# Hymba decode step on one core: the order of the attention units, from tile after tile to two alternating streams

## The chip, the cores and the metric

The kernel is one launch on one core of a Trainium2 chip. It is written engine by engine: TensorE (PE), VectorE (DVE), ScalarE (ACT), GpSimd (POOL) and SyncE (SP) each run their own list of instructions in order and wait for one another on semaphores. The metric is the device time of one execution in microseconds (us); the median of several runs counts. A lower time is better.

## What is computed

One layer of a hybrid decoder, for a prompt of 1024 tokens and for 8 sample tokens with 4096 cached positions each. Both pass through an input projection, native sparse attention (NSA, 8 heads, 2 key/value heads) beside an S5 state-space group, an output projection, cross-attention into 256 memory tokens and a SwiGLU network. The change touches the NSA of the prompt. It has three branches, whose outputs are summed under gates:

```
o_c, p = cmp_attention(q, blocks, qpos, table)        # compressed: blocks of 32 tokens
idx, valid = select_blocks(p, qpos)                    # up to 16 of 64-token blocks
o_s = ... sel_attention(qc, kv, ic, vc, pc, table)     # selected
o_w = window_prompt(q, kvw, table)                     # window of 512 tokens
return combine_branches(gates, o_c, o_s, o_w)
```

For 1024 prompt tokens there are 16 blocks of 64, so the selected branch takes every block up to the query's own: plain causal attention. In the sample's NSA the compressed branch runs over all cached rows, and its scores pick 16 blocks that are gathered from the paged cache.

## The kernel before, in words

The prompt is cut into 8 query tiles of 128 tokens. Attention goes by units `(i, h, br, k0, nk)`: tile i, head h, branch br, first key k0, number of keys nk. A tile has 17 units: one compressed unit (br 0) for all heads together, then for each head a selected unit (br 1) over 128(i+1) keys and a window unit (br 2) over 128(i+1) keys, at most 640. `attention_units` (line 82) lists the 136 units, tile 0 first. With "blocks" of 128 keys the selected units of one head have 36 over all tiles, the window units 30, so eight heads have 528.

Each engine runs its own loop over the places a in this list, with AHEAD = 2:

- PE (line 989): at place a the scores of unit a into PSUM (two matmuls for each piece of up to 512 keys, against the low and the high part of the keys, `kL` and `kH`), then the transposes of the weights of unit a-2, then the product with the values of unit a-3.
- DVE (line 2483): at place a it clips the sum of unit a-2's weights, adds the bias to the scores of unit a and takes their minimum (line 2532, one custom instruction; window units of tiles 4 to 7 need two, lines 2528 and 2532), then reads out the product of unit a-3 and adds it to the tile's output (line 2561).
- ACT (line 1778): at place a the Exp of unit a (it waits for DVE's reduce), then the copy of unit a-2's transposed weights from PSUM to the buffer `PT` (it waits for PE's transposes), from which PE takes them for the product.

All PSUM slots rotate in one planned order (`psum_plan`). The scaled queries of a head (`qS`, 4 buffers) are made two heads ahead by ACT (`queries_hi`, line 1768) and DVE (`queries_lo`, line 2473).

The sample's compressed branch is worked into the same loops by place, not by tile (lines 96 to 100):

```
LINE_AT = {SUMS_AT + 3 * n: n for n in range(4 * DB)}
BETWEEN = {a + 1: [("sT", n)] for a, n in LINE_AT.items()}
```

At places 2, 5, 8, ..., 95 one of 32 gathered cache lines is taken: DVE weights it at the end of place a (`weigh_line`, one 128x2048 product), PE sums it by 16 accumulating transposes at the end of place a+1 (line 757), DVE adds the result at place a+2 (`add_line`). POOL gathers line n+1 meanwhile into three buffers (line 1482). Eight small projections follow at places 99 to 113, and at places 122, 124, 127 and 130 the scores, the block selection and the indices of the sample's selected blocks ("sc", "sps", "scT", "sov", "ix1", "ix2"). Once "ix2" is read, POOL gathers the selected rows (line 1531). After the attention comes the tail: the S5 group's gating product, then transposes of the gathered rows among others. SP starts the gating weights when the scores of the last unit are done (line 721).

Of the kernel before, what the change touches and what calls it, by code (L numbers as in the profile page):

```python
# [16 lines left out]
P = 128  # L17
# [61 lines left out]
    return (i * P, P) if i < NT else (T, DB)  # L79


def attention_units():

    out = []
    for i in range(NT):
        out.append((i, 0, 0, 0, 4 * (i + 1)))
        for h in range(NH):
            out.append((i, h, 1, 0, P * (i + 1)))
            k0 = max(0, i - 4) * P
            out.append((i, h, 2, k0, P * (i + 1) - k0))  # L90
    return out

# [32 lines left out]
TAIL += [("gT", n) for n in range(8, 2 * DB)]  # L127

KV_AT = {4: 1, 8: 2, 13: 3, 18: 5, 22: 6, 26: 7}


def unit_number(i, h, br):
    return i * (2 * NH + 1) + (2 * h + br if br else 0)


LAG = 3
# [100 lines left out]
def hymba_step(nc, x_prompt, x_sample, cache_kv_cmp, cache_kv_sel, cache_kv_win, state_ssm_re, state_ssm_im,  # L237
# [4 lines left out]
               s_kv_cmp, s_kv_sel, s_kv_win, s_ssm_re, s_ssm_im):  # L242
    U = psum_plan()
    AT = attention_units()
    ctx = ExitStack()
    with ctx:
        def sb(name, shape, dt=F32):
# [491 lines left out]
        def _(pe):  # L739
# [249 lines left out]
            for a in range(n_at + AHEAD + 1):  # L989
                if a < n_at:  # L990
                    i, h, br, k0, nk = AT[a]
                    lo = 64 * (h % 2)
                    s = open_(("SC", a))
                    if br == 0:

                        for h in range(NH):
                            lo, c = 64 * (h % 2), 512 * (h % 2) + h // 2 * CB
                            ins = mm(s[:, c:c + nk], qT[lo:lo + 64, h // 2, i * P:(i + 1) * P],
                                     kcT[lo:lo + 64, h // GQ, 0:nk])
                    else:  # L1000

                        n = (br - 1) * NKV + h // GQ
                        if a == 1:
                            pe.wait_ge(k_lo, 1)
                        u = i * NH + h
                        if br == 1:
                            pe.wait_ge(q_lo, u + 1)
                        for c in range(0, nk, 512):
                            w = min(512, nk - c)
                            mm(s[:, c:c + w], qS[:, u % QS], kL[:, n, k0 + c:k0 + c + w], True, False)  # L1010
                            ins = mm(s[:, c:c + w], qS[:, u % QS], kH[:, n, k0 + c:k0 + c + w], False, True)
                    ins.then_inc(filled, 1)
                t = a - AHEAD
                if 0 <= t < n_at:
                    nk = AT[t][4]
                    pe.wait_ge(exp_ready, t + 1)
                    s = open_(("TR", t))
                    if AT[t][2] == 0:
                        for h in range(NH):
                            c = (h % 2 * 4 + h // 2) * nk  # L1020
                            ins = tr(s[0:nk, h * P:(h + 1) * P], Pm[:, t % NPM, c:c + nk])
                    else:
                        for c in range(0, nk, P):
                            ins = tr(s[:, c:c + P], Pm[:, t % NPM, c:c + P])
                    ins.then_inc(filled, 1)
                t -= 1
                if t >= 0:
                    i, h, br, k0, nk = AT[t]
                    g = h // GQ
                    read_out(pe, ("TR", t))  # L1030
                    s = open_(("PV", t))
                    if br == 0:
                        for h in range(NH):
                            g = h // GQ
                            ins = mm(s[:, h * HD:(h + 1) * HD], PT[0:nk, t % 2, h * P:(h + 1) * P],
                                     vc[0:nk, g * HD:(g + 1) * HD])
                    else:
                        tiles, c = nk // P, (br - 1) * P + g * HD
                        for n in range(tiles):
                            ins = mm(s[:, 0:HD], PT[:, t % 2, n * P:(n + 1) * P], vkeep[:, k0 // P + n, c:c + HD],  # L1040
                                     n == 0, n == tiles - 1)
                    ins.then_inc(filled, 1)
                for key in BETWEEN.get(a, []):
                    compressed_branch(key)
# [540 lines left out]
        def _(act):  # L1585
# [181 lines left out]
            n_at = len(AT)  # L1767
            def queries_hi(u):

                i, h = u // NH, u % NH  # L1770
                lo = 64 * (h % 2)
                if u >= QS:
                    full(act, ("SC", unit_number((u - QS) // NH, (u - QS) % NH, 2)))
                f(qS[lo:lo + 64, u % QS], qT[lo:lo + 64, h // 2, i * P:(i + 1) * P]).then_inc(q_hi, 1)

            for u in range(2):
# [1 line left out]
            for a in range(n_at + AHEAD + 1):  # L1778
                if a < n_at:
                    i, h, br, _, nk = AT[a]  # L1780
                    if br == 1 and i * NH + h + 2 < NT * NH:
                        queries_hi(i * NH + h + 2)
                if a < n_at and br == 0:
                    act.wait_ge(c_raw, i + 1)
                    f(Pm[:, a % NPM, 0:NH * nk], Pm[:, a % NPM, 0:NH * nk], ACT.Exp, scale=SC).then_inc(exp_ready, 1)
                elif a < n_at:

                    r = a % 8 + (40 if br == 2 and i >= 4 else 0)
                    read_out(act, ("SC", a))
                    f(Pm[:, a % NPM, 0:nk], Pm[:, a % NPM, 0:nk], ACT.Exp, bias=st[:, r:r + 1], scale=-1.0,  # L1790
                      accum_out=st[:, 16 + a % 8:17 + a % 8]).then_inc(exp_ready, 1)
                t = a - AHEAD
                if 0 <= t < n_at:
                    key, nk = ("TR", t), AT[t][4]
                    full(act, key)
                    if t >= 2:
                        full(act, ("PV", t - 2))
                    rows, w = (nk, NH * P) if AT[t][2] == 0 else (P, nk)
                    free(f(PT[0:rows, t % 2, 0:w], slot(key)[0:rows, 0:w]), key)
                for key in BETWEEN.get(a, []):  # L1800
                    compressed_branch(key)
# [292 lines left out]
        def _(dve):  # L2094
# [377 lines left out]
            n_at = len(AT)  # L2472
            def queries_lo(u):

                i, h = u // NH, u % NH
                lo = 64 * (h % 2)
                dve.wait_ge(q_hi, u + 1)
                tt(qS[64 - lo:128 - lo, u % QS], qT[lo:lo + 64, h // 2, i * P:(i + 1) * P], qS[lo:lo + 64, u % QS],
                   ALU.subtract).then_inc(q_lo, 1)
# [3 lines left out]
            for a in range(n_at + AHEAD + 1):  # L2483
                if a < n_at:
                    i, h, br = AT[a][0:3]
                    if br == 1 and i * NH + h + 2 < NT * NH:
                        queries_lo(i * NH + h + 2)
                t = a - AHEAD - 1
                if t + 1 >= 0 and t + 1 < n_at:
                    rn = (t + 1) % 8  # L2490
# [53 lines left out]
                if t >= 0:  # L2544
# [11 lines left out]
                                slot(key)[:, 0:NH * HD].rearrange("p (h d) -> p h d", h=NH),  # L2556
                                bcast(cst[:, 2], [P, NH, HD])), key)
                    else:
                        read_out(dve, ("PV", unit_number(i, h, br - 1)))
                        dve.wait_ge(dve_gate, t + 1)  # L2560
                        free(v.scalar_tensor_tensor(o, p_, w, o, ALU.mult, ALU.add), key)
                if t + 1 >= 0 and t + 1 < n_at:
# [375 lines left out]
```

## Time and profile before

| what | value |
|---|---|
| time, median of 3 runs | 2157.81 us (2154.43 to 2159.86) |
| time of the profiled execution | 2150.13 us |
| its span, from the first to the last instruction | 2148.3 us |
| mean granted clock of PE | 0.936 |
| busy share of PE, DVE, ACT, POOL | 91%, 45%, 29%, 7% |
| chain that ended last | PE 43%, DVE 3%, ACT 1% of the span |

The span lies inside the execution's time; the 1.8 us between them are start and end. Busy times of PE are modelled at their ends, so a busy PE is not PE at its peak. The granted clock is a mean over a stretch: PE runs at one of two levels, 1.2 and 2.4 GHz, and 1.00 is all of the stretch at the higher. The attention begins at about 423 us with the first scores of place 1 and ends at 870.4 us with DVE's last sum; it is a fifth of the span.

### The profile page before, as it was taken

Reading aid. Unit: us, or ns where it says so; the run is one execution under the profiler, and the core shown is the slowest. Engines: PE = TensorE matmul, PEld = TensorE weight load, DVE = VectorE, ACT = ScalarE, POOL = GpSimd, SP = SyncE. Lnnn points to the kernel's source line nnn. Section 1 sums busy time; section 2 is a strip of 40 time slices with the busy share of each in tenths; the row PEclk is TensorE's granted clock in tenths of the full one; section 3 lists DMA queues with packets and bytes.
Section 4 is the critical chain, followed back from the end, with each engine's and each line's share of the span. In section 5 each row is a group of like instructions: output and inputs, shape, how many; then the busy total and the mean of one; then the engine's idle time right before and its main releaser. Section 6 shows DMA issues by size and latency. Waiting matters only on the chain. (4 is left out here: it accounts for less than half of the span.)

```text
span 2148.3 us, 29286 instructions
## 1 busy us (share of the span) xinstructions
PE 1956.2 (91%) x11780; PEld 1697.0 (79%) x11780; DVE 971.5 (45%) x2337; ACT 623.4 (29%) x1228; POOL 142.1 (7%) x211
## 2 busy tenths in 40 slices
PE   6799899777899998868999889989999999999996
PEld 5486555376788887656996667989999999999996
DVE  6937962656777654405223355333131323232225
ACT  4022111423444554523224236311111111111122
POOL 2000011211110000120000220000000000000000
PEclk9899999768999998966998999999999999999997
DMA  6050030333333001970311211112021111111102
GB/s 167 21 169 11 25 113 0 130 116 115 124 124 122 2 1 38 229 165 30 119 59 59 99 49 30 30 59 59 30 60 40 50 40 57 33 56 42 50 21 79
DMA packets 126845, 151.77 MB, mean 71 GB/s; under 512 B 12896, under 2 KB 110352, under 8 KB 120536
## 3 DMA queue, kind: packets, MB, share of 16 engines
q1 hardware_dynamic: 110648, 72.33, 11.5%
q0 software_dynamic: 14336, 72.24, 11.0%
q10 hardware_dynamic: 1728, 5.34, 0.7%
q8 instruction: 95, 1.56, 0.3%
q14 instruction: 38, 0.31, 0.0%
HBM read 141.75 MB, written 12.32 MB: 72 GB/s over the span
## 5 line engine op out<-in xcount | busy, mean ns | idle before, releaser
L749 PE MATMUL PS<-A 128*128 128x64 f32 (+14 forms) x3568 | 679.0, 351 | 32.2 <-issue 15.4
L749 PEld LDWEIGHTS PS<-A 128*128 128x128 f32 (+4 forms) x3568 | 489.3, 191 | 206.6 <-issue 87.8
L1590 ACT ACTIVATE A<-PS 128x256 f32<-128x256 f32 (+17 forms) x371 | 194.8, 541 | 389.6 <-PE PS L749 345.9
L753 PE MATMUL PS<-ident,A 128*128 128x128 f32 (+6 forms) x1462 | 226.5, 298 | 87.4 <-ACT A L1590 29.2
L753 PEld LDWEIGHTS PS<-ident,A 128*128 128x128 f32 (+6 forms) x1462 | 179.8, 149 | 121.5 <-issue 23.8
L2099 DVE TENSOR_TENSOR A<-A 128x16 f32<-128x16 f32 (+14 forms) x285 | 214.9, 762 | 108.2 <-ACTq L1910 58.6
L749 PE MATMUL PS<-hH,wL 128*128 128x384 f32 (+1 forms) x1056 | 226.4, 320 | 1.2 <-DVE hL L2099 1.2
L749 PE MATMUL PS<-hH,wH 128*128 128x384 f32 (+1 forms) x1056 | 226.1, 319 | 0.0
L749 PE MATMUL PS<-hL,wH 128*128 128x384 f32 (+1 forms) x1056 | 225.7, 319 | 0.0
L1590 ACT ACTIVATE A<-A,st 128x640 f32<-128x640 f32 (+9 forms) x149 | 116.8, 784 | 225.5 <-DVE st L2532 215.0
L2099 DVE TENSOR_TENSOR wL<-wRaw,wH 128x1024 fp32r<-128x1024 f32 (+2 forms) x76 | 82.2, 1082 | 205.7 <-ACT wH L1590 205.6
L749 PEld LDWEIGHTS PS<-hH,wL 128*128 128x128 f32 x1056 | 171.2, 188 | 2.6 <-issue 1.3
L749 PEld LDWEIGHTS PS<-hH,wH 128*128 128x128 f32 x1056 | 171.8, 188 | 0.0
L749 PEld LDWEIGHTS PS<-hL,wH 128*128 128x128 f32 x1056 | 171.1, 188 | 0.0
L2099 DVE TENSOR_TENSOR A<-A,PS 128x768 f32<-128x768 f32 (+2 forms) x136 | 82.4, 640 | 118.2 <-PE PS L749 115.5
L1590 ACT ACTIVATE wH<-wRaw 128x1024 fp32r<-128x1024 f32 (+2 forms) x76 | 71.7, 943 | 189.4 <-PE PS L749 189.4
L749 PE MATMUL PS<-gH,wL 128*128 128x384 f32 x528 | 114.2, 325 | 8.0 <-DVE A L2904 5.0
L749 PE MATMUL PS<-gH,wH 128*128 128x384 f32 x528 | 111.5, 319 | 0.0
L749 PE MATMUL PS<-gL,wH 128*128 128x384 f32 x528 | 111.3, 319 | 0.0
L2099 DVE TENSOR_TENSOR gRaw<-gRaw,PS 128x768 f32<-128x768 f32 (+1 forms) x44 | 28.5, 688 | 177.4 <-PE PS L749 177.4
L757 PE MATMUL PS<-ident,A 128*128 128x128 f32 x512 | 80.5, 324 | 22.4 <-DVE A L2099 22.4
L749 PEld LDWEIGHTS PS<-gH,wL 128*128 128x128 f32 x528 | 85.2, 189 | 13.9 <-issue 13.9
(280 smaller groups left out, 1929.4 us busy)
## 6 DMA issues: line engine op xcount, KB each, us to landing
wRaw<-in_ffn_wi SPq DMA_DIRECT2D x44, 512.0 KB, 3.8
wRaw<-in_ffn_wo SPq DMA_DIRECT2D x28, 384.0 KB, 3.0
A<-in_cache_mem_kv POOLq DMA_DIRECT2D x16, 512.0 KB, 3.9
A<-in_x_prompt SPq DMA_DIRECT2D x8, 512.0 KB, 7.2
A<-in_w_in SPq DMA_DIRECT2D x8, 512.0 KB, 9.5
A<-in_xkv SPq DMA_DIRECT2D x8, 512.0 KB, 3.9
A<-bias_by_distance POOLq DMA_DIRECT2D x8, 512.0 KB, 3.8
A<-out SPq DMA_DIRECT2D x16, 256.0 KB, 5.3
```

What stands on the lines that cost most here:

```text
L749: return nc.tensor.matmul(out, lhsT=lhsT, rhs=rhs, start=start, stop=stop, skip_group_check=True)
L753: return nc.tensor.transpose(out, in_, ident[b:b + n, b:b + n])
L757: return nc.tensor.matmul(out, lhsT=in_, rhs=ident[:, :], is_transpose=True, start=start, stop=stop, skip_group_check=True)
L1590: return a_.activation(out, in_, func, **kw)
L2099: return v.tensor_tensor(out, a, b, op)
```

## The change

`attention_units` makes two streams of the same units. The long one goes through tiles 7, 6, 5 and 4, the short one through tiles 0, 1, 2 and 3, with the order inside a tile as before. The list begins with four long units (APART = 4); then one short and one long unit alternate, and four short units of tile 3 close it. So tile 7 goes with 0, 6 with 1, 5 with 2 and 4 with 3. Whatever was found by arithmetic on i and h (the place of a unit, the number of a head in the query buffers, the count of compressed units) is now looked up in the list. What hangs on places (lines, projections, selection) keeps its place numbers. No instruction is added, removed or resized.

```
+APART = 4
 def attention_units():
-    out = []
-    for i in range(NT):
-        out.append((i, 0, 0, 0, 4 * (i + 1)))
-        for h in range(NH):
-            out.append((i, h, 1, 0, P * (i + 1)))
-            k0 = max(0, i - 4) * P
-            out.append((i, h, 2, k0, P * (i + 1) - k0))
+    long = [u for i in range(NT - 1, NT // 2 - 1, -1) for u in tile_units(i)]
+    short = [u for i in range(NT // 2) for u in tile_units(i)]
+    out = long[:APART]
+    for n, unit in enumerate(short):
+        out += [unit] + long[APART + n:APART + n + 1]
     return out
...
+def unit_places():
+    units = {u[0:3]: a for a, u in enumerate(attention_units())}
+    heads = [u[0:2] for u in attention_units() if u[2] == 1]
+    compressed = [u[0] for u in attention_units() if u[2] == 0]
+    return units, heads, compressed
...
-                        u = i * NH + h
+                        u = HEADS.index((i, h))
...
-                    full(act, ("SC", unit_number((u - QS) // NH, (u - QS) % NH, 2)))
+                    full(act, ("SC", PLACE[HEADS[u - QS] + (2,)]))
...
-                    act.wait_ge(c_raw, i + 1)
+                    act.wait_ge(c_raw, COMPRESSED.index(i) + 1)
...
-                        read_out(dve, ("PV", unit_number(i, h, br - 1)))
+                        read_out(dve, ("PV", PLACE[(i, h if br == 2 else 0, br - 1)]))
```

On PE around one cache line in the first tile of the list. `kL,qS` and `kH,qS` are scores, `ident,A` (L753, L769) transposes of weights, a bare `A` the value product, and L757 or L773 with x16 the line's transposes. Before, in tile 0:

```order
L757 MATMUL PS<-ident,A 128x128 x16
L749 MATMUL PS<-kL,qS 128x128
L749 MATMUL PS<-kH,qS 128x128
L753 MATMUL PS<-ident,A 128x128
L749 MATMUL PS<-A 128x64
```

Now, tiles 7 and 0 in turn:

```order
L765 MATMUL PS<-kL,qS 128x128
L765 MATMUL PS<-kH,qS 128x128
L769 MATMUL PS<-ident,A 128x128
L765 MATMUL PS<-A 128x64 x5
L773 MATMUL PS<-ident,A 128x128 x16
L765 MATMUL PS<-kL,qS 128x512
L765 MATMUL PS<-kH,qS 128x512
L765 MATMUL PS<-kL,qS 128x128
L765 MATMUL PS<-kH,qS 128x128
L769 MATMUL PS<-ident,A 128x128 x8
L765 MATMUL PS<-A 128x64
```

Before, the same five rows follow three times to a line. Now the product of a long unit (x5, a window unit of tile 7) follows the short transposes, and this line's 16 transposes stand between it and the next long scores; the line after it falls behind a short product.

On ACT in tile 7, an Exp is `A,st<-A,st` and the copy of transposed weights `A<-PS`. Before:

```order
L1590 ACTIVATE A,st<-A,st 128x1024
L1590 ACTIVATE A<-PS 128x1024
L1590 ACTIVATE A,st<-A,st 128x640
L1590 ACTIVATE A<-PS 128x640
L1590 ACTIVATE qS<-A 64x128
```

Now:

```order
L1606 ACTIVATE A,st<-A,st 128x1024
L1606 ACTIVATE A<-PS 128x640
L1606 ACTIVATE A,st<-A,st 128x128
L1606 ACTIVATE A<-PS 128x128
L1606 ACTIVATE A,st<-A,st 128x640
L1606 ACTIVATE A<-PS 128x1024
L1606 ACTIVATE qS<-A 64x128
```

The Exp of a unit still stands ahead of the copy of the unit two places back, which is now the previous one of its own stream; between two long units stand the Exp and the copy of a short one.

## Rows read from the trace of the kernel before

**Rows 1.** The page, busy time of each engine: us, share, instructions.

```profile
PE 1956.2 (91%) x11780; PEld 1697.0 (79%) x11780; DVE 971.5 (45%) x2337; ACT 623.4 (29%) x1228; POOL 142.1 (7%) x211
```

**Rows 2.** By stretch: us, busy PE, PEld, DVE, ACT, POOL (instructions), clock, DMA, GB/s.

```profile
423.00:472.50 49.50, 38.30 (x198) 34.43 (x198) 28.72 (x126) 15.33 (x59) 4.79 (x5) 0.64 0.28 92
472.50:526.90 54.40, 41.15 (x256) 37.21 (x256) 32.96 (x127) 16.99 (x58) 7.65 (x8) 0.78 0.38 123
526.90:576.00 49.10, 42.19 (x298) 37.25 (x299) 35.77 (x128) 20.34 (x58) 6.62 (x7) 0.92 0.40 137
...
627.40:684.30 56.90, 54.01 (x435) 49.76 (x433) 42.22 (x143) 27.27 (x59) 7.62 (x8) 1.00 0.34 109
```

**Rows 3.** Timeline of tile 7, one ring: start, us, engine, line, what, [idle, releaser].

```profile
851.72 0.48 PE L749 MATMUL PS<-kL,qS 128*128 128x512 f32 x1
...
852.93 1.23 DVE L2532 CUSTOM_DVE_ANT_0 A<-PS,A 128x1024 f32<-128x1024 f32 x1 [0.57 <-PE PS L749]
...
854.20 1.15 ACT L1590 ACTIVATE A<-A,st 128x1024 f32<-128x1024 f32 x1 [2.65 <-DVE st L2532]
...
855.35 1.00 ACT L1590 ACTIVATE A<-PS 128x1024 f32<-128x1024 f32 x1
...
856.50 1.97 PE L749 MATMUL PS<-A 128*128 128x64 f32 x16 [0.41 <-ACT A L1590]
...
858.28 0.47 PE L749 MATMUL PS<-kL,qS 128*128 128x512 f32 x1
```

**Rows 4.** Timeline, two 896-key Exps of tile 6 and one 640-key window unit.

```profile
783.39 1.04 ACT L1590 ACTIVATE A<-A,st 128x896 f32<-128x896 f32 x1 [1.69 <-DVE st L2532]
...
789.29 1.04 ACT L1590 ACTIVATE A<-A,st 128x896 f32<-128x896 f32 x1 [1.54 <-DVE st L2532]
...
854.64 0.48 PE L749 MATMUL PS<-kL,qS 128*128 128x512 f32 x1
...
856.69 0.83 ACT L1590 ACTIVATE A<-A,st 128x640 f32<-128x640 f32 x1 [0.33 <-DVE st L2532]
...
857.51 0.68 ACT L1590 ACTIVATE A<-PS 128x640 f32<-128x640 f32 x1
...
860.16 1.23 PE L749 MATMUL PS<-A 128*128 128x64 f32 x10
...
861.19 0.48 PE L749 MATMUL PS<-kL,qS 128*128 128x512 f32 x1
```

**Rows 5.** Timeline, the compressed unit of tile 7.

```profile
793.05 1.08 PE L749 MATMUL PS<-kcT,A 64*128 64x32 f32 x16
...
796.06 0.42 ACT L1590 ACTIVATE A<-A 128x256 f32<-128x256 f32 x1 [2.77 <-DVE A L2099]
...
804.21 1.99 PE L749 MATMUL PS<-vc,A 32*128 32x64 f32 x16
```

**Rows 6.** Timeline, one cache line in tile 4.

```profile
657.36 0.48 PE L749 MATMUL PS<-kL,qS 128*128 128x512 f32 x1
...
657.86 2.28 DVE L2099 TENSOR_TENSOR A<-A 128x2048 f32<-128x2048 f32 x1
...
660.20 1.97 PE L757 MATMUL PS<-ident,A 128*128 128x128 f32 x16
...
661.92 0.47 PE L749 MATMUL PS<-kL,qS 128*128 128x512 f32 x1
```

**Rows 7.** Timeline, Exps ahead of and behind the sample's steps.

```profile
813.52 1.15 ACT L1590 ACTIVATE A<-A,st 128x1024 f32<-128x1024 f32 x1 [1.72 <-DVE st L2532]
...
839.64 1.15 ACT L1590 ACTIVATE A<-A,st 128x1024 f32<-128x1024 f32 x1 [2.86 <-DVE st L2532]
```

**Rows 8.** Timeline, a cache line in tile 0.

```profile
432.32 3.32 PE L757 MATMUL PS<-ident,A 128*128 128x128 f32 x16
```

**Rows 9.** Timeline, the first gather of selected rows and the last sum.

```profile
848.73 0.99 POOL L1531 DMA_INDIRECT A<-in_cache_kv_sel,line  x1 [155.72 <-DVEq L2467]
...
870.40 0.28 DVE L2561 SCALAR_TENSOR_TENSOR A<-PS,st,A 128x64 f32<-128x64 f32 x1 [0.77 <-PE PS L749]
```

More of the change, by code:

```diff
@@ L79, in token_tile, with tile_units @@
     return (i * P, P) if i < NT else (T, DB)
-def attention_units():
-    out = []
-    for i in range(NT):
-        out.append((i, 0, 0, 0, 4 * (i + 1)))
-        for h in range(NH):
-            out.append((i, h, 1, 0, P * (i + 1)))
-            k0 = max(0, i - 4) * P
-            out.append((i, h, 2, k0, P * (i + 1) - k0))
-    return out
+def tile_units(i):
+    out = [(i, 0, 0, 0, 4 * (i + 1))]
+    for h in range(NH):
+        out.append((i, h, 1, 0, P * (i + 1)))
+        k0 = max(0, i - 4) * P
+        out.append((i, h, 2, k0, P * (i + 1) - k0))
+    return out
+APART = 4
+def attention_units():
+    long = [u for i in range(NT - 1, NT // 2 - 1, -1) for u in tile_units(i)]
[3 more added lines that the diff above has]
+        out += [unit] + long[APART + n:APART + n + 1]
+    return out
+def unit_places():
[3 more added lines that the diff above has]
+    return units, heads, compressed
 SUMS_AT = 2
@@ L129 @@
 KV_AT = {4: 1, 8: 2, 13: 3, 18: 5, 22: 6, 26: 7}
-def unit_number(i, h, br):
-    return i * (2 * NH + 1) + (2 * h + br if br else 0)
 LAG = 3
@@ L244, in hymba_step @@
     AT = attention_units()
+    PLACE, HEADS, COMPRESSED = unit_places()
     ctx = ExitStack()
@@ L1768, in queries_hi @@
             def queries_hi(u):
-                i, h = u // NH, u % NH
+                i, h = HEADS[u]
                 lo = 64 * (h % 2)
                 if u >= QS:
-                    full(act, ("SC", unit_number((u - QS) // NH, (u - QS) % NH, 2)))
+                    full(act, ("SC", PLACE[HEADS[u - QS] + (2,)]))
                 f(qS[lo:lo + 64, u % QS], qT[lo:lo + 64, h // 2, i * P:(i + 1) * P]).then_inc(q_hi, 1)
@@ L1780, in _ @@
                     i, h, br, _, nk = AT[a]
-                    if br == 1 and i * NH + h + 2 < NT * NH:
-                        queries_hi(i * NH + h + 2)
+                    if br == 1 and HEADS.index((i, h)) + 2 < NT * NH:
+                        queries_hi(HEADS.index((i, h)) + 2)
                 if a < n_at and br == 0:
-                    act.wait_ge(c_raw, i + 1)
+                    act.wait_ge(c_raw, COMPRESSED.index(i) + 1)
                     f(Pm[:, a % NPM, 0:NH * nk], Pm[:, a % NPM, 0:NH * nk], ACT.Exp, scale=SC).then_inc(exp_ready, 1)
@@ L2473, in queries_lo @@
             def queries_lo(u):
-                i, h = u // NH, u % NH
+                i, h = HEADS[u]
                 lo = 64 * (h % 2)
@@ L2485, in _ @@
                     i, h, br = AT[a][0:3]
-                    if br == 1 and i * NH + h + 2 < NT * NH:
-                        queries_lo(i * NH + h + 2)
+                    if br == 1 and HEADS.index((i, h)) + 2 < NT * NH:
+                        queries_lo(HEADS.index((i, h)) + 2)
                 t = a - AHEAD - 1
```

## Prediction

> **What bounds the kernel now.** I read the page first: TensorE (PE) counts as busy for 91% of the span [rows 1], so an idle engine elsewhere is worth nothing by itself. The page's line groups put the attention into helper lines that other stages share, so the next view is the busy time by stretch, cut at the first Exp of each query tile [rows 2]. There the attention has two regimes. Tile 4 takes 56.9 us with PE busy for 54.0 at the full clock. Tile 0, with a fifth of its keys, takes 49.5 us, PE busy for 38.3, at a granted clock of 0.64; tile 1 has 0.78 and tile 2 0.92. Short tiles are bound by something that hardly depends on the number of keys. Mixing them with long tiles is the obvious cure, so the question is what ends the wait inside a mixed stretch.
>
> The timeline of the last tile answers for the long units. Follow one 1024-key unit a [rows 3]: its scores begin on PE at 851.72, VectorE (DVE) reduces them from 852.93, ScalarE (ACT) takes the Exp from 854.20, then ACT copies the transposed weights of unit a-2 from 855.35, PE's value product of a-2 starts at 856.50 after 0.41 us idle, released by that copy, and only behind it, at 858.28, stand the scores of unit a+2. That is a ring over four in-order queues, 6.56 us for every second unit, and PE sits at its end. PE's work for two units nearly fills the ring in tile 7 (0.41 idle), so the ring doesn't show as a loss there. It becomes the bound as soon as the unit between is short.
>
> **The ring by size.** 1024 keys: 6.56. 896 keys: 5.90, from Exp to Exp [rows 4]. So 0.66 for 128 keys, and by that step about 5.2 for 768 and 4.5 for 640. A 640-key window unit has two reduces: 2.05 from scores to Exp, 0.82 for the Exp, 0.83 for copy and hand-over (0.68 and the 0.15 seen at 856.50), 1.03 of value product [rows 3, 4], in all 4.73.
>
> **The change part by part.**
>
> *The list.* No instruction is added or removed; every unit keeps its shapes. In PE's new rows in the section on the change, long and short units alternate on PE. As a short unit stands between a and a+2, the ring of the long stream is unchanged: same scores, reduce, Exp, copy, product. The short unit's transposes, products, Exp and copy fit in the time that PE and ACT wait in it: PE's work is (6.56 - 0.41) / 13 = 0.47 for 128 keys (13 blocks in tile 7's two units). For tiles 4 and 3, the closest fit, that is 1.9 us for the short unit and some 0.55 for the long transposes, in 2.7 to 2.9 between the end of the long scores and the product. So the sum goes by the long stream, not by PE. It has eight heads: 8 x (6.56 + 5.90 + 5.2 + 4.5) + 32 x 4.73 = 328.7, less one window ring at the start, where four long units stand together: **324**.
>
> *Compressed units.* Three of tiles 6, 5 and 4 stand in the long stream: 3.0 from scores to Exp, 793.05 to 796.06 [rows 5], 0.3 of Exp, 1.15 copy, 1.92 product (804.21 and the next matmul at 806.13, so 1.9 of the 1.99), 6.4 each: **19**. The four of the short stream lie in the ring's waits: **2**.
>
> *The last four units* are short ones of tile 3, two rings of 3.9 by the 0.66 step: **8**.
>
> *The cache lines.* All 32 keep their unit numbers (every third from 2 to 95), so they now fall on long and short units in turn. Behind a long unit the 16 transposes stand between its stream's value product and the next long scores, as PE's new rows show: 1.72, 660.20 to 661.92 [rows 6], goes wholly into the ring, 16 times 27.5. Behind a short unit, DVE's 2.28 us weighting starts once the long product is read and ends 2.8 after the long scores began (657.36 to 657.86 + 2.28); the reduce would have started 0.9 (640 keys) to 1.2 (1024) after them. So 1.6 to 1.9, with the query subtraction up to 2.2: I take 1.85, 15 times 28. Its transposes hide behind the Exp and copy that follow. With the one at the start: **58**. Bounds: nothing for the 15 that DVE might hide (-28), and 3.4 each, what a line adds to three units of 384 keys in tile 2 at full clock, for all (+43).
>
> *The sample's steps* at units 122 to 130 take DVE and PE away from the units. From 813.52 to 839.64 pass 26.1 us for two rings of 6.56 [rows 7]: 13 lost. The same instructions now meet shorter units: **13**, bounds 8 to 16.
>
> *The clock.* At half clock 16 transposes took 3.32 [rows 8], at full clock 1.97 [rows 6], 1.7 times. PE's part of a head in tiles 7 and 0 (scores and products, 1.0 + 1.78 and 0.7 + 1.03, and two thirds of a line's 1.72) grows by 4 us of 13.8 there, 30%. The changed stretch waits on PE more than tile 2 did and less than tile 1; between their 0.92 and 0.78 I take 0.85, that is 2.4 GHz for 70% and 1.2 for 30% of 110 us: **10**. Bounds: 3 (only the start) and 37 (below).
>
> *Queues beside.* The query copies go by the new list of heads: a copy for two heads on waits for the scores of a unit two places back instead of three, long done. SP starts the next weights after the scores of the last unit, now 9 us before the end [rows 4, 9], then some 6; the gating product that needs them starts after. POOL's gather of selected rows starts when the index step of unit 130 is read: now at 848.73 [rows 9], 22 us before the last sum at 870.40. Behind it will stand one long unit and four of tile 3, some 13 us. Up to 9 us of cover go; the first gating product takes PE before these rows are needed, and I give back **2**, with 0 and 9 as bounds.
>
> *Sum.* From 424, where the stream starts: 324 + 19 + 2 + 8 + 58 + 13 + 10 = 434, so the attention ends at 858 instead of 870.4, and with 2 given back the kernel gains 10. The profiled execution took 2150.1, so 2140 for it; the median of the three runs is 7.7 above it, and 10 below the median is **2148**. About 0.3%, 6.5 us, is what a measurement here tells from no change.
>
> *A rule and the row.* Rows 2 show two regimes with different limits. The Trainium skill, Perfetto Trace Analysis, section "Optimization Strategy", says that where the most contended engine changes over time, interleaving the regimes may improve performance. By the rule, long units would fill PE's waits in short ones, and the result would be the first rival's. By rows 3 the wait is a ring that the long unit carries with it, and the sum stays at 10 us.
>
> **The rivals.**
>
> 1. *PE becomes the bound.* Work at full clock: 0.47 per 128 keys times 528 blocks is 250, 8 x 4 for compressed units, 32 x 1.72 for lines: 337. By the same count tile 4 (80 blocks, 5.3 lines) has 51 us of work in 56.9, 90%; 337 at 90% is 375, with the sample's 13 an end at 812: 58 faster, 2100. For it: PE is next to full in tiles 4 to 6. Against: in-order ACT puts Exp a ahead of copy a-2, which the change leaves, as ACT's rows show.
>
> 2. *Slower: the clock stays down.* One mechanism: in tiles 7/0 and 6/1 PE waits in each ring, and the clock is granted as in tiles 0 and 1, mean 0.71, at half for 58%. Then 58% of 30% of 110 and of 105 us, 37 instead of 10: 27 more, 17 slower, **2175**. With the clock alike in both pairs the gain is gone at a mean of 0.84, and 6.5 us are lost at 0.79. For it: tiles 0 and 1. Against: the long products keep PE at work for longer pieces than any unit there. The Trainium skill, TensorE: Matmul & The Clock Gate, section "HAM oscillation", warns that matmul groups parted by repeated waits run at half rate, which speaks against the change and for this rival.
>
> 3. *No change:* lines at 2.2 each instead of 1.85, or the whole 9 us of gather cover lost: 2155 to 2160. The order tables exclude that the list is not in effect.
>
> **How the numbers follow.** Forecast 0.45, with 3 to 20 gained as its own range; rival 1 0.1; rival 2 0.2; rival 3 0.25. Faster by over 0.3%: 0.38 of the forecast, rival 1, 0.02 of rival 3: 0.5. Slower: rival 2 and 0.03 of rival 3: 0.23. Within: 0.27. The range ends at 26 below the forecast, where all short-line costs vanish, and at rival 2, 2176; rival 1 and the outer part of rival 2 are left out.
>
> **What would show it.** Right: Exps of 1024-key units about 6.6 us apart with a 128-key unit between, over 8 with a line; PE idle ahead of the long product, released by ACT's copy; the stretch of tiles 7 and 0 about 120 us; the last sum near 858. Wrong: PE without waits there, or long Exps 5 us apart (rival 1), a clock under 0.8 in the first 220 us (rival 2), or DVE waiting for the gathers after the attention (rival 3).

## The result and the profile after

The changed kernel takes 2178.25 us (median of 4, 2173.36 to 2184.68) beside 2158.84 for the kernel before on the same chip: a ratio of 1.0114, 95% interval [1.0088, 1.0140]. It is slower by about 25 us by the ratio (19 by the medians), where 10 faster was forecast; 2178 lies just above the range. The two profiled executions, 2173.4 and 2150.1, differ by 23.2.

Nothing moved between engines. The page's first part, as [rows 1]:

```profile
PE 1957.5 (90%) x11780; PEld 1696.5 (78%) x11780; DVE 972.7 (45%) x2337; ACT 623.0 (29%) x1228; POOL 142.0 (7%) x211
```

The whole difference lies in the attention. From here on its length is taken from the first compressed Exp to the end of DVE's last sum: 445.2 us before (425.46 to 870.68), 467.7 after (425.37 to 893.07), so 22.5 of the 23.2 are there. The view by stretch, cut at the compressed Exps of tiles 7, 6, 5 and 4, so one row for each pair of tiles (columns as in [rows 2]):

```profile
425.37:537.40 112.03, 93.77 (x664) 85.84 (x663) 68.33 (x239) 43.16 (x104) 11.55 (x12) 0.88 0.27 91
537.40:657.99 120.59, 97.27 (x724) 89.33 (x724) 75.52 (x270) 47.06 (x116) 12.33 (x13) 0.94 0.31 108
657.99:772.95 114.96, 100.23 (x754) 92.28 (x754) 77.18 (x270) 49.11 (x116) 9.52 (x10) 0.93 0.23 79
772.95:893.07 120.12, 106.28 (x713) 94.77 (x711) 61.30 (x296) 58.84 (x147) 4.71 (x6) 0.86 0.11 25
```

PE idles 14 to 23 us in every pair, where tile 4 alone had 3 idle of 57 [rows 2]. Over the whole attention, before and now:

```profile
425.46:870.69 445.23, 395.53 (x2852) 360.94 (x2853) 281.81 (x1071) 199.16 (x483) 38.10 (x41) 0.90 0.26 84
425.37:893.07 467.70, 397.54 (x2850) 362.22 (x2849) 282.33 (x1071) 198.17 (x483) 38.11 (x41) 0.90 0.23 76
```

So the loss is idle time of PE, 70.2 us instead of 49.7; its busy time and its mean granted clock stayed. What it waits for is in the view of waits, PE's rows within the attention (us in total, times, longest). First the kernel before:

```profile
PE PS L757 <- DVE A L2099: 22.4, 24, 3.1
...
PE PS L749 <- ACT A L1590: 11.8, 25, 1.4
PE PS L753 <- ACT A L1590: 6.2, 14, 0.8
```

The changed kernel (line numbers are 16 higher: 765 for 749, 769 for 753, 773 for 757, 1606 for 1590, 2115 for 2099, 2548 for 2532, 2577 for 2561):

```profile
PE PS L765 <- ACT A L1606: 31.7, 41, 1.6
PE PS L769 <- ACT A L1606: 15.4, 19, 1.5
...
PE PS L773 <- DVE A L2115: 10.3, 12, 1.1
```

PE's wait for the line work halved (22.4 to 10.3); its wait for ACT went from 18.0 to 47.1. The timeline of the changed kernel shows the second (start, us, engine, line, what, [idle, releaser]): a ring of tiles 7/0, two of tiles 4/3, and the end.

```profile
501.64 0.83 ACT L1606 ACTIVATE A<-A,st 128x640 f32<-128x640 f32 x1 [4.59 <-DVE st L2548]
...
502.47 1.00 ACT L1606 ACTIVATE A<-PS 128x1024 f32<-128x1024 f32 x1
...
503.62 0.30 PE L769 MATMUL PS<-ident,A 128*128 128x128 f32 x1 [0.88 <-ACT A L1606]
503.76 1.96 PE L765 MATMUL PS<-A 128*128 128x64 f32 x16
505.52 0.48 PE L765 MATMUL PS<-kL,qS 128*128 128x512 f32 x1
...
508.58 1.15 ACT L1606 ACTIVATE A<-A,st 128x1024 f32<-128x1024 f32 x1 [3.04 <-DVE st L2548]
...
825.53 0.83 ACT L1606 ACTIVATE A<-A,st 128x640 f32<-128x640 f32 x1 [1.28 <-DVE st L2548]
...
830.35 0.83 ACT L1606 ACTIVATE A<-A,st 128x640 f32<-128x640 f32 x1 [2.11 <-DVE st L2548]
...
833.11 0.48 PE L765 MATMUL PS<-kL,qS 128*128 128x512 f32 x1
...
834.01 0.58 ACT L1606 ACTIVATE A<-PS 128x512 f32<-128x512 f32 x1
834.49 0.30 ACT L1606 ACTIVATE qS<-A 64x128 fp32r<-64x128 f32 x1
...
834.82 0.29 DVE L2115 TENSOR_TENSOR qS<-A,qS 64x128 fp32r<-64x128 f32 x1 [1.13 <-ACT qS L1606]
...
835.21 0.81 DVE L2548 CUSTOM_DVE_ANT_0 A<-PS,A 128x640 f32<-128x640 f32 x1
...
836.07 0.83 ACT L1606 ACTIVATE A<-A,st 128x640 f32<-128x640 f32 x1 [1.28 <-DVE st L2548]
...
892.79 0.28 DVE L2577 SCALAR_TENSOR_TENSOR A<-PS,st,A 128x64 f32<-128x64 f32 x1 [0.60 <-PE PS L765]
...
896.76 5.44 PE L765 MATMUL PS<-A 128*128 128x384 f32 x9 [4.01 <-DMA A<-in_glu_w]
```

The first five rows are the ring of [rows 3]: Exp, copy of the unit two places back, product, scores. One thing is new: the short unit's transposes (503.62) wait for that copy too, 0.88 us, and stand directly ahead of the long product. That is so only behind a cache line or one of the sample's small projections. Each of these takes one of the four PSUM slots in turn (`psum_plan`), and the slot that comes up for the short transposes is then the one that the copy still reads. All 19 waits in the row "L769 <- ACT", 15.4 us, stand there: 14 behind a line, 5 behind a projection. In tiles 4/3 a second chain is tied to it. At 833.11 the scores of the 640-key unit begin, but their reduce starts only at 835.21: DVE stands before ACT's half of a query split (1.13 us), and that comes behind a copy in ACT's queue. The last two rows answer to [rows 9]: the end of the attention has become 22 us later, and the wait for the gating weights was 4.0 us.

### The profile page after: what moved, and what is told of

It reads as the page before. It is cut to its first block and busy times, and to the rows that moved or that the text cites. A ratio compares the mean times of both kernels' runs of the same rounds, so it can differ in the third digit from the quotient of the medians.

```text
span 2171.6 us, 29286 instructions
## 1 busy us (share of the span) xinstructions
PE 1957.5 (90%) x11780; PEld 1696.5 (78%) x11780; DVE 972.7 (45%) x2337; ACT 623.0 (29%) x1228; POOL 142.0 (7%) x211
## 5 line engine op out<-in xcount | busy, mean ns | idle before, releaser
L769 PE MATMUL PS<-ident,A 128*128 128x128 f32 (+7 forms) x1462 | 229.4, 301 | 95.9 <-ACT A L1606 36.0
L1606 ACT ACTIVATE A<-PS 128x640 f32<-128x640 f32 (+17 forms) x371 | 194.9, 542 | 388.9 <-PE PS L765 344.8
L769 PEld LDWEIGHTS PS<-ident,A 128*128 128x128 f32 (+7 forms) x1462 | 181.4, 151 | 131.4 <-ACT A L1606 29.7
L765 PE MATMUL PS<-gL,wH 128*128 128x384 f32 x528 | 111.4, 319 | 0.0
L2115 DVE TENSOR_TENSOR gRaw<-gRaw,PS 128x768 f32<-128x768 f32 (+1 forms) x44 | 28.6, 689 | 177.6 <-PE PS L765 177.6
L765 PE MATMUL PS<-kL,qS 128*128 128x512 f32 (+3 forms) x192 | 78.6, 409 | 18.1 <-DVE qS L2115 11.8
## 6 DMA issues: line engine op xcount, KB each, us to landing
A<-in_w_in SPq DMA_DIRECT2D x8, 512.0 KB, 10.3
```

Of the source, the lines that this page charges most:

```text
L765: return nc.tensor.matmul(out, lhsT=lhsT, rhs=rhs, start=start, stop=stop, skip_group_check=True)
L769: return nc.tensor.transpose(out, in_, ident[b:b + n, b:b + n])
L1606: return a_.activation(out, in_, func, **kw)
L2115: return v.tensor_tensor(out, a, b, op)
```

## The experiments

Three theories. **The ring:** with one long and one short unit in turn, every long unit sits on the same ring through ACT's queue. **VectorE and the lines:** weightings, query differences and reductions set the pace. **Order:** it is not the alternation but the places at which lines and sample steps now stand. A table of all runs follows behind them; "attention" there is one profiled execution each.

**e1 and e2: the copy first.** In ACT's loop the copy goes ahead of the Exp, on the changed list (e1) and on the list before (e2):

```diff
+                t = a - AHEAD
+                if 0 <= t < n_at:
+                    ... copy ("TR", t) into PT
                 if a < n_at and br == 0:
                     ... Exp
-                t = a - AHEAD
-                if 0 <= t < n_at:
-                    ... copy ("TR", t) into PT
```

> ScalarE's copy of the transposed probabilities of the unit two places back goes ahead of the exponential of the place's own unit; nothing else changes. In the changed kernel TensorE waits 47.1 us for ScalarE between 424 and 893 us (before: 18.0 us between 424 and 871). Theory 'queue order on ScalarE': these waits arise because the copy stands behind the exponential, so that every product waits for the exponential of two places later. Then TensorE's waits for ScalarE fall below 20 us and the time falls by 25 to 35 us, to 2143 to 2153. Rival 'VectorE': the reductions, sums, query differences and weightings set the pace and ScalarE only passes it on; then the waits move to other names and the time stays at 2170 to 2182. Rival 'slot': the copy still comes late because TensorE's transposes come late; then it gains under 10 us.

> The same swap in the kernel before. Theory 'queue order on ScalarE': the kernel before has little of this ring, 18.0 us of TensorE's waits, and gains at most that, 5 to 15 us, to 2144 to 2154. Rival 'VectorE': no change, 2155 to 2162. If it loses, the exponential that now waits for the transposes is what sets the pace, 2165 or more.

Measured: e1 2116.4, ratio to before 0.9824 [0.9783, 0.9865]; e2 2137.1, ratio 0.9913 [0.9878, 0.9948]. The attention is 60.5 us shorter than the changed kernel's, and 20.7 shorter in e2. PE's waits in the attention of e1:

```profile
PE PS L773 <- DVE A L2115: 19.5, 24, 1.6
...
PE PS L765 <- ACT A L1606: 1.4, 4, 0.5
PE PS L769 <- ACT A L1606: 0.3, 1, 0.3
```

The 47.1 us for ACT are down to 1.7, and the gain is larger than that sum and than any theory gave (25 to 35; in e2 5 to 15). The whole attention of e1 by the view of stretches says why:

```profile
426.38:833.57 407.19, 370.57 (x2850) 346.38 (x2849) 281.00 (x1071) 204.76 (x483) 38.05 (x41) 0.94 0.27 86
```

Of the 60.5 us, 33.5 are idle time of PE (70.2 to 36.6). The other 27.0 are busy time, for the same instructions, at a granted clock of 0.94 instead of 0.90. "VectorE" as the bound falls, and so does "slot" (under 10 us).

**e3: the query difference later.** On the changed kernel, DVE's `queries_lo` goes from the head of a place behind its reduce:

```diff
-                    if br == 1 and HEADS.index((i, h)) + 2 < NT * NH:
-                        queries_lo(HEADS.index((i, h)) + 2)
 ...
+                if a < n_at:
+                    i, h, br = AT[a][0:3]
+                    if br == 1 and HEADS.index((i, h)) + 2 < NT * NH:
+                        queries_lo(HEADS.index((i, h)) + 2)
                 if a - 2 in LINE_AT:
```

> VectorE's part of the query split goes from the head of a place to behind the place's reduction, so that the sum and the reduction do not stand behind ScalarE's part of it, which comes after ScalarE's copy. In the changed kernel VectorE waits 49.1 us for it (38 waits). Theory 'queue order on ScalarE' gives it a share of the rings only where the two streams are about equally long (tiles 4 and 3: about 1 us a head, 8 heads, and some of 5 and 2): 5 to 15 us, 2163 to 2173. Rival 'VectorE': it is the main cause, 20 us or more, under 2158. If nothing moves (2174 to 2182) the wait is covered in every ring.

Measured: 2165.6, ratio 1.0063 [1.0039, 1.0088]; attention 453.0, 14.7 less. DVE's wait for ACT's half falls from 49.1 to 8.8 us (24.4 with one wait of 15.6 that begins before the attention). It was a term of the ring that the forecast did not have, though not only in the tiles expected: by the compressed Exps, 5.9 us are saved in tiles 7/0, 5.8 in 5/2 and 6.1 in 4/3, and 3.1 lost in 6/1. In the profiled execution (2172.4 us) the end gave 12.7 of the 14.7 back: from the last sum to the end of the span 1291.3, in the changed kernel 1278.6.

**e4: tiles 7 to 0 in sequence.**

```diff
-    long = [u for i in range(NT - 1, NT // 2 - 1, -1) for u in tile_units(i)]
 ...
+    out = []
+    for i in range(NT - 1, -1, -1):
+        out += tile_units(i)
     return out
```

> The changed kernel with its list replaced by tiles 7, 6, ..., 0 one after the other, no alternation: it tells the two parts of the change apart. Theory 'alternation': the loss is the alternation's own, from rings that span two streams; in sequence the same units cost what they cost before, and the time is 2150 to 2165, with the line work now under the long tiles as the only gain and the sample steps over tile 0 as the only loss. Rival 'descending order': the loss comes from where the line work and the sample steps now stand (weightings and transposes ahead of long units, sample steps beside the last short ones); then the sequence is as slow as the changed kernel or slower, 2172 to 2190.

Measured: 2128.7, ratio 0.9888 [0.9847, 0.9929]; attention 410.9. Neither theory gave this: the descending order alone is a gain, 34.3 us of attention against the kernel before, and the alternation on top of it costs 56.8. Tiles 7 and 1 of e4 by stretch, then its whole attention:

```profile
424.56:489.16 64.60, 59.27 (x460) 54.74 (x460) 42.70 (x134) 31.27 (x57) 4.88 (x5) 0.96 0.24 82
764.88:794.38 29.50, 25.04 (x201) 22.00 (x199) 18.13 (x117) 18.76 (x71) 0.00 (x0) 1.00 0.00 1
...
424.56:835.48 410.92, 372.37 (x2850) 338.31 (x2849) 280.40 (x1070) 198.45 (x483) 38.17 (x41) 0.95 0.25 83
```

Tile 1 without lines takes 29.5 us at the full clock; with lines it took 54.4 at 0.78 [rows 2]. Of the 34.3 us against the kernel before, 23.2 are busy time of PE (395.5 to 372.4) at a clock of 0.95 instead of 0.90, and 11.1 are idle time.

**e5 and e6: combinations.** e5 is the list of e4 with the copy first, e6 the changed list with both edits of e1 and e3.

> Tiles 7 to 0 in sequence (as in e4) with ScalarE's copy ahead of its exponential (as in e1). Theory 'queue order on ScalarE': in e4 TensorE still waited 22 us for ScalarE; most of it goes from the attention, 10 to 20 us, and the time is 2110 to 2120 as far as the first gating product does not hang on its weights' transfer instead (11.5 us in e4, which would then grow). Rival 'TensorE is the bound in sequence': no change against e4, 2125 to 2132. If alternation is worth something once the ring is gone, this stays above e1's 2116.

> Edits of e1 and e3 together on the changed order. In e1 TensorE waits only 2 us for ScalarE, but VectorE still waits 46.8 us for ScalarE's part of the query split. Theory: that wait lies on the ring only while the copy stands behind the exponential; with the copy first it is covered, 2112 to 2119. Rival 'VectorE': the wait is a term of its own, another 5 to 14 us, 2102 to 2111.

Measured: e5 2100.5, ratio 0.9757 [0.9726, 0.9788], better than either theory and the fastest kernel that leaves nothing out; e6 2122.8, ratio 0.9852 [0.9809, 0.9896], the same as e1 within the intervals though above both ranges expected, so with the copy first the later query difference gains nothing. Tiles 7 and 0 of e5 by stretch (lines of code stand 2 lower there than in the changed kernel):

```profile
424.76:481.41 56.65, 56.59 (x462) 53.25 (x462) 42.73 (x134) 32.76 (x58) 4.79 (x5) 0.98 0.28 94
...
768.70:809.06 40.36, 32.78 (x151) 29.76 (x151) 22.96 (x145) 15.47 (x62) 4.70 (x6) 0.54 0.13 29
```

PE has no idle left in tile 7. The attention is 26.6 us shorter than in e4 and the time 28.2. One row of PE's waits in e5 belongs to the end of the attention:

```profile
PE PS L763 <- DMA A<-in_glu_w: 13.0, 1, 13.0
```

The first gating product waits for its weights, which SP starts when the last scores are done; in the changed kernel that was 4.0 us.

**e7 and e8: lines nearly free**, on the changed kernel and on the one before:

```diff
-                tt(r, r, posB...)
+                tt(r[:, 0:1], r[:, 0:1], posB...[:, 0:1])
 ...
-                        for r in range(ROWS):
+                        for r in range(1):
```

> Changed kernel, each line's weighting cut to the first of its 16 row halves and each line's 16 transposes to 2, so that the compressed sums of the sample branch are left out for the most part. The forecast gave the lines 58 us of the attention's 434. Theory 'ring': they cost about that, 45 to 60 us, and the ring with its exponential stays: 2118 to 2133. Rival 'lines': their cost was what the forecast had too low, since a weighting stands ahead of a long unit's reduction and its transposes ahead of the long scores: 75 us or more, under 2105.

> The same cut in the kernel before. If the lines cost it as much as the changed kernel (the two differ by 10 us at most), the loss of the changed kernel is not in the lines. By e4, where tiles 1 and 2 without lines took 29.5 and 44.1 us instead of 54.4 and 49.1, they cost the kernel before some 40 to 55 us: 2100 to 2117. Rival 'lines': under 25 us here, over 2130, against 75 or more in the changed kernel.

Measured: e7 2138.8, ratio 0.9935 [0.9902, 0.9968], attention 423.2; e8 2075.6, ratio 0.9643 [0.9611, 0.9675], attention 366.3. So the lines cost 78.9 us before and 44.5 after, neither of which was expected: the alternating list pays less for the lines and still loses. Without lines the two kernels are 56.9 us apart. The pairs of e7:

```profile
427.13:531.24 104.11, 89.34 (x524) 81.00 (x523) 49.22 (x239) 43.02 (x104) 11.49 (x12) 0.75 0.30 99
531.24:636.69 105.45, 89.44 (x570) 81.39 (x570) 54.75 (x270) 46.80 (x117) 12.38 (x13) 0.81 0.37 123
636.69:734.03 97.34, 84.48 (x600) 76.46 (x600) 55.84 (x270) 48.82 (x116) 9.58 (x10) 0.90 0.29 93
734.03:850.37 116.34, 101.75 (x713) 90.06 (x711) 61.23 (x296) 58.51 (x147) 4.70 (x6) 0.90 0.12 26
```

The clock fell with the transposes gone, from 0.88 to 0.75 and from 0.94 to 0.81 in the first two pairs, so I infer that 44.5 is what is left of a larger saving, and that 423.2 is longer than the rings would be at the clock of the changed kernel.

**e9 and e10: two long, two short.** A place is tied to the second place after it, so there are two rings, of the odd and of the even places. Two and two puts both kinds of unit on both.

```diff
-    for n, unit in enumerate(short):
-        out += [unit] + long[APART + n:APART + n + 1]
+    for n in range(0, len(short), 2):
+        out += short[n:n + 2] + long[APART + n:APART + n + 2]
```

> The changed list with two units of the long stream, then two of the short one, and so on; the order of operations on every engine as in the changed kernel, the exponential ahead of the copy. The ring links a place with the second place after it, so that there are two of them, one of the odd and one of the even places. One long, one short puts all long units on one ring; two and two puts long and short in turn on both, each with the mean of the two. Theory 'all long units on one ring': TensorE's waits for ScalarE fall from 47 us below 22, the attention shortens by 35 to 55 us, 2120 to 2143. Rival 'mixing as such' (query differences, slots of PSUM, line work on both sides, the clock): these are as they were, 2165 to 2182.

> The list of e9 with ScalarE's copy ahead of its exponential. Theory 'all long units on one ring': list and swap cure the same thing, so the swap gives much less here than the 62 us between the changed kernel and e1: 10 to 25, as in the kernel before (e2) and in sequence (e5), and the time is 2100 to 2118. If the swap gives 40 or more again, e9 left the ring in place and the theory falls.

Measured: e9 2148.9, ratio 0.9986 [0.9961, 1.0010], attention 432.1, 35.6 less than the changed kernel's by the list alone. PE's waits for ACT in e9:

```profile
PE PS L765 <- ACT A L1606: 11.9, 23, 0.7
...
PE PS L769 <- ACT A L1606: 6.8, 13, 1.1
```

That is 18.7, as in the kernel before. The whole attention of e9:

```profile
426.30:858.37 432.07, 384.29 (x2850) 351.44 (x2849) 281.02 (x1071) 199.04 (x483) 37.98 (x41) 0.93 0.25 82
```

Of the 35.6 us, 22.4 are idle time of PE and 13.2 busy time, at a clock of 0.93 instead of 0.90. The time is above the 2120 to 2143 expected; in the profiled executions the end gave back 13.6 us (from the last sum to the end of the span 1292.1, in the changed kernel 1278.6). e10: 2121.5, ratio 0.9858 [0.9836, 0.9881]; the swap now gives 28.6 us of attention, as in sequence (26.6), not 60.5. That is a little above the 10 to 25 expected, and the time lies above the 2100 to 2118; a swap worth 40 or more, which would have left the ring in place, is out.

**e11: lines later in the kernel before.**

```diff
-LINE_AT = {SUMS_AT + 3 * n: n for n in range(4 * DB)}
+LINE_AT = {34 + 2 * n: n for n in range(4 * DB)}
```

> The kernel before with its 32 lines at places 34, 36, ..., 96 (tiles 2 to 5) instead of 2, 5, ..., 95. From the kernel before and e8 a line costs 3.7 us in tile 0 (47.1 against 28.6 for five), 3.3 in tile 1, 2.5 in tile 2, 1.8 in tile 3, 1.7 in tile 4 and 1.5 in tile 5. With 8, 9, 8 and 7 lines in tiles 2 to 5 that is 60 us instead of 75. Theory 'cover': a line is cheap beside a long unit and dear beside a short one, and that is what e4 gains: 10 to 20 us, 2132 to 2145. Rival 'direction': e4 gains from long tiles first and short ones last; then nothing here, 2150 to 2160.

Measured: 2140.9, ratio 0.9944 [0.9923, 0.9965], 12 us less, as "cover" said. Where a line stands is worth something without any change of the list. The prices were too low, though: in the profiled executions the attention is only 7.1 us shorter (438.1 against 445.2), not 15. Tiles 3 and 4, with a line at every second place, take 66.4 and 66.3 us, 26 and 19 more than nearly without lines (e8, 40.5 and 46.9).

**e12: e5 with an earlier end.** The first gating weights go to another half of their slots, and the sample's steps stand sooner:

```diff
-                    full(sp, ("SC", len(AT) - 1))
+                    full(sp, ("SC", 4 * (2 * NH + 1) - 1))
+                c0 = 4 * P if first_glu <= it < first_glu + 4 else 0
 ...
-BETWEEN.update({122: ["sc"], 124: ["sps", "scT"], 127: ["sov", "ix1"], 130: ["ix2"]})
+BETWEEN.update({110: ["sc"], 112: ["sps", "scT"], 116: ["sov", "ix1"], 119: ["ix2"]})
```

> e5 with two edits for its end: the first gating weights go to the half of their slots that no unit of tiles 3 to 0 reads, and are loaded once tile 4 is scored; the sample's steps stand at places 99 to 119 instead of 99 to 130. In e5 from the attention's end to the program's end pass 1290 us, in the kernel before 1278, and 13.0 us of it is TensorE's wait for these weights. Theory: 12 to 25 us off e5's 2100, 2075 to 2088. Rival 'next wait': the selected rows or the window rows come as late as the weights did, 2095 to 2102.

Measured: 2101.3, ratio 0.9758 [0.9736, 0.9779]: nothing against e5. The 13.0 us wait is gone from PE's list, and the end still comes 1291 us after the last sum. Two of PE's rows of e12, and behind them the row of e5 that answers to the second:

```profile
844.84 7.42 PE L769 MATMUL PS<-ident,A 128*128 128x128 f32 x40 [3.14 <-DMA A<-out]
...
899.77 1.82 PE L769 MATMUL PS<-ident,A 121*64 121x121 f32 x8 [7.07 <-DMA A<-new_selected_row]
...
899.96 1.82 PE L767 MATMUL PS<-ident,A 121*64 121x121 f32 x8 [7.81 <-DMA A<-new_selected_row]
```

The rival holds: the window rows (3.14 us) are late next, and the selected rows, though their indices are ready sooner, are used at the same time as in e5. PE waited for them there already.

**e13 and e14: e1 and e5 without the lines**, with the cut of e7.

> e1 (alternating, copy first) with the line work cut as in e7: each weighting to the first of 16 row halves, each line's transposes from 16 to 2, so that most of the sample's compressed sums are left out. Theory 'lines': what keeps e1 24 us of attention behind e5 is that lines stand beside short units, so e13 and e14 come within 8 us of each other in the length of the attention. Rival 'mixing': 15 us or more stay between them. Granted clock: it fell from 0.90 to 0.84 in the attention of e7, where the lines' transposes were gone; if it falls here too, part of the gain is given back, in both orders. Numbers: attention of e13 355 to 370 us, time 2070 to 2085.

> e5 (tiles 7 to 0 in sequence, copy first) with the same cut. e5 pays about 51 us for its lines by the tiles of e4 against those of e8, so the attention falls from 385 to 335 to 350 us, time 2055 to 2068 as far as the end (first gating weights, selected rows) doesn't hold it up. Theory 'lines': within 8 us of e13's attention; rival 'mixing': 15 us or more below it.

Measured: e13 2056.3, ratio 0.9569 [0.9534, 0.9604], attention 342.2; e14 2035.7, ratio 0.9473 [0.9441, 0.9504], attention 321.1, both shorter than expected. They stay 21.1 apart, so what e1 lacks against e5 is the mixing, not the lines, which cost 65.0 and 63.2 there. The pair 4/3 of e13 ahead of the sample's steps, and from them to the end:

```profile
664.04:724.00 59.96, 59.89 (x476) 55.92 (x475) 36.82 (x183) 40.52 (x101) 0.00 (x0) 0.97 0.01 2
724.00:768.51 44.51, 40.16 (x239) 36.88 (x238) 23.99 (x114) 19.81 (x46) 4.68 (x6) 0.73 0.26 58
```

Tiles 7 and 4 of e14, in which PE has no idle left:

```profile
425.75:475.32 49.57, 49.57 (x392) 46.18 (x392) 33.29 (x134) 32.41 (x58) 4.97 (x5) 0.97 0.32 107
569.88:612.77 42.89, 42.89 (x360) 40.90 (x359) 30.83 (x143) 28.09 (x59) 5.74 (x6) 1.00 0.43 146
```

In e14 tiles 4 and 3 take 79.6 us and tile 0 with the sample's steps 37.8; in e13 the pair 4/3 with these steps takes 104.5. The other pairs take 237.7 in e13 and 241.5 in e14, there with tile 0 and the steps. With 13 us for the steps on both sides, 9 of the 21 us lie in the first three pairs and 12 in the last. But 13 is too little: by e13's Exps five rings with the steps take 39.9 us (716.88 to 756.77), where five like those just before (3.70 and 4.64 in turn) take 20.4. No run took the steps away, so what they cost in each place, and what the mixing costs apart from them, stays open.

What the runs add up to, attention in us:

| list | Exp first | copy first | Exp first, no lines | copy first, no lines |
|---|---|---|---|---|
| 0 to 7 in sequence | 445.2 (before) | 424.5 (e2) | 366.3 (e8) | |
| 7 to 0 in sequence | 410.9 (e4) | 384.3 (e5) | | 321.1 (e14) |
| one long, one short | 467.7 (after) | 407.2 (e1) | 423.2 (e7) | 342.2 (e13) |
| two long, two short | 432.1 (e9) | 403.5 (e10) | | |

Besides: e3 453.0, e6 409.5, e11 438.1, e12 385.3. From before to after: the descending order -34.3 (e4); mixing 21.2 (e4 to e9); all long units on one ring 35.6 (e9 to after). Sum +22.5. With the copy first the same three steps are -40.2 (e2 to e5), 19.1 (e5 to e10) and 3.7 (e10 to e1): of the three only the last hangs on the Exp that stands ahead of the copy.

## Why the prediction was wrong

**The mechanism was right, the ring sum was not.** The ring was the bound, as e1 and e9 show, and rival 1 (PE becomes the bound) failed for the reason given. But the step "the ring of the long stream is unchanged ... so the sum goes by the long stream", 324 us, was too low. By pairs, with 6.4 for each later compressed unit, 1.8 for each of 10, 11 and 11 lines, the 10 of clock in tiles 7/0, whose 110 us it was worked out from, and in the last pair 8 for the last units and 13 for the sample's steps:

| pair | rings | lines | clock | forecast | measured | e7, no lines |
|---|---|---|---|---|---|---|
| 7/0 | 85.6 | 18 | 10 | 113.6 | 112.0 | 104.1 |
| 6/1 | 91.4 | 20 | | 111.4 | 120.6 | 105.5 |
| 5/2 | 85.8 | 20 | | 105.8 | 115.0 | 97.3 |
| 4/3 | 101.2 | | | 101.2 | 120.1 | 116.3 |

Without lines the forecast has 374, e7 423.2: 49 too little in the rings, part of it the lower clock there. The lines came to 44.5, not 58: 13.5 too much. That tiles 7/0 come out is luck: without lines 95.6 against 104.1, and 18 for the lines against 7.9. The miss grows toward 4/3, where long and short are nearest in size.

**What was missing in it.** First, a term: the query split, 14.7 us (e3). I had called the query copies "long done", having looked only at the scores that they wait for, and not at DVE, which stands before them, nor at the copy ahead of them in ACT's queue.

Second, that "the short unit's transposes, products, Exp and copy fit". In time they do, and PE's price of 0.47 was right. In e13, where PE hardly waits in this pair, one head of tiles 4 and 3 (from one window Exp to the next, 703.73 to 712.24) takes 8.5 us, the work that the forecast had in a ring of 9.23:

```profile
703.73:712.24 8.51, 8.44 (x68) 7.71 (x68) 5.51 (x28) 6.34 (x15) 0.00 (x0) 1.00 0.00 0
```

But they do not fit in order: behind a line or a projection the short transposes stand ahead of the long product and wait for the same copy, through the PSUM slots. No run moved the slots, so what this costs is known only as PE's wait, 15.4 us.

Third, sizes in the pair 4/3. The Exps at 825.53 (selected), 830.35 (window) and 836.07 (selected) are 4.82 and 5.72 us apart, where the forecast had 4.73 and 4.5. The window ring came out; the selected one, in which DVE waits for the query split, is 1.2 longer. That makes 10.5 us for eight heads, of which e3 gave back 6.1 in this pair. The eight small projections, which now stand here, had no term: six rings from 777.69 to 814.43 take 36.7 us, six like the two shown would take 31.6 (the compressed unit of tile 3 is among them). And the sample's steps cost some 18, not 13: five rings with them, 836.07 to 879.67, take 43.6 us, five like those two 25.9. As an estimate from these rows that is 20 us, beside the 18.9 that were missing. How the 9.2 missing in each of 6/1 and 5/2 divide, no run shows.

Two slips changed nothing in the forecast: the upper bound of the lines is 51 above the 58, not 43 (32 lines at 3.4), and the compressed Exp takes 0.42 in [rows 5], not 0.3.

**The rivals.** Rival 2 named the right time, 2175, for a wrong reason: the clock was 0.88 and 0.94 in tiles 7/0 and 6/1, not 0.71. The Trainium skill, TensorE: Matmul & The Clock Gate, section "HAM oscillation", warns of half rate where waits part the matmuls; its case has longer waits, for DMA. These two pairs do not show it: with 18 and 23 us of PE's waits they had 0.88 and 0.94, and in e7, with 15 and 16 us of waits, 0.75 and 0.81. Against rival 3's "lines at 2.2" speaks e7, by which the lines cost less than forecast.

**The clock, the sample's steps, the end.** The clock came about as forecast (0.85; measured 0.88 in tiles 7/0, and 0.90 over the attention in both kernels); no run shows its price in us. The steps were too low, as said. The tail term (2) was about right: 22.5 of 23.2 us lie in the attention.

**The gain that the forecast overlooked.** It took the list for one change. It is two: descending order and alternation. The first gains 34 us, and only in part because lines stand beside long units. For that part: e8 against the kernel before gives 3.7 us for a line in tile 0 and 1.7 in tile 4, in tile 6 of e4 it is about 1.6 (64.0 with six lines, against 54.2 without any in e8), and e11 gains by places alone. Another part is the order itself, by the clock: 23.2 of the 34.3 us are PE's busy time for the same instructions. Tile 1 with its lines nearly free has a clock of 0.74 behind tile 0 (e8):

```profile
452.90:487.57 34.67, 30.16 (x174) 25.56 (x172) 21.41 (x127) 17.00 (x58) 7.64 (x8) 0.74 0.55 177
```

Behind tile 2, in e4, it has 1.00 and takes 29.5 us. No run has the descending list with the Exp first and without lines, so the shares stay open. The Trainium skill, Perfetto Trace Analysis, section "Optimization Strategy", says that interleaving stretches with different limits may improve performance. Here it did not: on top of the descending order the alternation cost 56.8 us with the Exp first and 22.9 with the copy first; what paid was the descending order.

## What to carry to other kernels

In a loop of in-order queues, find how many places a wait reaches back: with two, odd and even places are separate rings, and a list that alternates large and small loads one of them with everything large. Look first for an operation that stands ahead of older work in a queue; swapping Exp and copy was worth 20 to 60 us of the attention in every order of the list. When a change reorders a list, split it: here one half gained 34 us and the other lost 57. And before a gain is put down to waits, split it into idle and busy time: in e1 the busy time of the same instructions fell by 27 of 60.5 us.

## What was not expected of the hardware

Taking work from PE can lower its clock: without the lines' transposes the granted clock of the attention's first pair went from 0.88 to 0.75 (e7), though PE idled less there (14.8 us instead of 18.3). A product of 10 matmuls in this pair of e7, and one in tiles 4/3 of the changed kernel:

```profile
492.69 2.37 PE L765 MATMUL PS<-A 128*128 128x64 f32 x10 [0.69 <-ACT A L1606]
...
832.00 1.30 PE L765 MATMUL PS<-A 128*128 128x64 f32 x10 [0.46 <-ACT A L1606]
```

It was not so everywhere: with the copy first, taking out the lines (e1 to e13) lowered the clock of the first pair from 0.97 to 0.89 and raised that of the second from 0.89 to 0.98. And the clock of a stretch depended on what stood ahead of it: tile 1 had 0.74 behind tile 0 and 1.00 behind tile 2.
